# Every fourth row of one gather phase multiplied on GpSimd and summed on ScalarE

### Which function is being tuned?

```python
def peer(h, wq, sub_keys, u_tab, v_tab):
    xs = h.reshape(-1, PEER_CHUNK, D)              # chunks of 128 tokens
    def block(xc):
        ...                                        # 128 experts (8 heads x top 16) for every token: eidx, g
        a = jax.nn.gelu(jnp.einsum('chkd,cd->chk', u_tab[eidx], xc))
        return jnp.einsum('chk,chkd->cd', g * a, v_tab[eidx])
```

### What does the change do?

In the first gather stage, phase 2, the rows j = 3, 7, ..., 107 (27 of 128) are set aside: DVE skips them. POOL multiplies each by the tokens' row, read from SBUF (mixed_v), right after issuing the gather of seven rows further on, and writes the product over the row; ACT then reads the product with an activation that sums into dots. The ACT sum is put where ACT's row counter is three past the row. Row r+10 of such a row is issued after ACT's sum. All waits on rows_used count only the rows that DVE still does, and the exponent and weights of the first 112 picks wait for ACT's sums too. Rows set aside still count in the rate by which DVE's rows are put between guest work. The rest of the diff replaces r by counted(r) in other waits.

```diff
 ROWS = 10
+ASIDE, ASIDE_BEHIND = 4, 7
...
     issued = [0]
 
+    def aside(r):
+
+
+        stage, row = divmod(r, 4 * PICKS)
+        phase, j = divmod(row, PICKS)
+        return stage == 0 and phase == 2 and j % ASIDE == ASIDE - 1 and j < EARLY - 4
+
+    def asides(r):
+        return sum(aside(i) for i in range(r))
+
+    def counted(r):
+
+
+        return r - asides(r)
...
-                sp.wait_ge(rows_used.sem, gathers_ahead(n) * 4 * PICKS)
+                sp.wait_ge(rows_used.sem, counted(gathers_ahead(n) * 4 * PICKS))
...
             self.block, self.s = block, s
-            self.first = rows_used.total
...
@@ -1897,16 +1914,21 @@
             if which == 0 and j == 0 and self.row:
                 self.keep(dve, t)
             if which == 0 and j == EARLY:
-                dve.wait_ge(rows_used.sem, r)
+                dve.wait_ge(rows_used.sem, counted(r))
+                if asides(r) > asides(r - EARLY):
+                    dve.wait_ge(asides_done.sem, asides(r))
                 self.ask(dve, t, 0, EARLY)
             if which == 0 and j == EARLY + WEIGH:
                 self.weigh(dve, t, 0, EARLY, 2 * (r // (2 * PICKS)) + 1)
             if which == 1 and j == 0:
-                dve.wait_ge(rows_used.sem, r)
+                dve.wait_ge(rows_used.sem, counted(r))
             if which == 1 and j == LATE - WEIGH:
                 self.ask(dve, t, EARLY, PICKS)
             if which == 1 and j == LATE:
                 self.weigh(dve, t, EARLY, PICKS, 2 * (r // (2 * PICKS)) + 2)
+            if aside(r):
+                self.row += 1
+                return
             dve.wait_ge(gathered[r % ROWS].sem, 16 * (r // ROWS + 1))
             src, weight = row_slot(r), dots[:, j:j + 1]
             if which == 0:
@@ -1917,11 +1939,11 @@
                 if j == 0:
...
+                    dve.wait_ge(rows_used.sem, counted(r))
                     dve.scalar_tensor_tensor(out=acc, in0=part, scalar=weight, in1=acc, op0=ALU.mult, op1=ALU.add)\
                        .then_inc(rows_used.sem, 1)
                 if j == PICKS - 1:
-                    dve.wait_ge(rows_used.sem, r + 1)
+                    dve.wait_ge(rows_used.sem, counted(r + 1))
                     dve.wait_ge(pe_rows.sem, v_index(r + 1))
                     self.store(dve, t)
...
@@ -1929,6 +1951,8 @@
         def scalar_rows(self, act, stop):
 
             while self.row_act < stop:
+                if self.row_act >= 3 and aside(self.first + self.row_act - 3):
+                    self.add_up(act, self.row_act - 3)
                 t, which, j, r = self.place(self.row_act)
                 self.row_act += 1
                 if which == 0 and j == EARLY:
@@ -1939,12 +1963,19 @@
                     continue
                 n = v_index(r)
                 if j == 0:
-                    act.wait_ge(rows_used.sem, r)
+                    act.wait_ge(rows_used.sem, counted(r))
                 if j == EARLY:
-                    act.wait_ge(rows_used.sem, r - EARLY + LATE + 1)
+                    act.wait_ge(rows_used.sem, counted(r - EARLY + LATE + 1))
                 if n >= DIAGS:
                     act.wait_ge(pe_rows.sem, n - DIAGS + 1)
                 act.activation(diags[n % DIAGS], ident, ACT.Copy, scale=dots[:, j:j + 1]).then_inc(diag_ready.sem, 1)
+
+        def add_up(self, act, row):
+
+
+            t, which, j, r = self.place(row)
+            act.wait_ge(multiplied.sem, asides(r + 1))
+            act.activation(row_slot(r), row_slot(r), ACT.Copy, accum_out=dots[:, j:j + 1]).then_inc(asides_done.sem, 1)
 
         def tensor_rows(self, pe, stop, behind=0):
 
...
@@ -2006,7 +2036,10 @@
                 if which == 0 and j == 0:
                     pool.wait_ge(picked.sem, picked0 + t % 2 + 1)
                 if back >= 0:
-                    pool.wait_ge(rows_used.sem, back + 1)
+                    if aside(back):
+                        pool.wait_ge(asides_done.sem, asides(back + 1))
+                    else:
+                        pool.wait_ge(rows_used.sem, counted(back + 1))
                     if back // PICKS % 2:
                         pool.wait_ge(pe_rows.sem, v_index(back) + 1)
                 if row < ROWS and r % ROWS == ROWS - 1:
@@ -2015,6 +2048,11 @@
                     out=row_slot(r), out_offset=None, in_=tables_dram[which],
                     in_offset=bass.IndirectOffsetOnAxis(ap=picks_u[:, t, j:j + 1], axis=0),
                 ).then_inc(gathered[r % ROWS].sem, 16)
+                beside = r - ASIDE_BEHIND
+                if row >= ASIDE_BEHIND and aside(beside):
+                    pool.wait_ge(gathered[beside % ROWS].sem, 16 * (beside // ROWS + 1))
+                    pool.tensor_tensor(out=row_slot(beside), in0=row_slot(beside), in1=mixed_v[:, 2 * s + 1, :],
+                                       op=ALU.mult).then_inc(multiplied.sem, 1)
 
         with nc.Block() as block:
             work = RowWork(block, s, [gelu_row[:, PICKS * i:PICKS * i + PICKS] for i in range(6)])
```

More of the change, by code:

```diff
@@ L38 @@
 ROWS = 10
+ASIDE, ASIDE_BEHIND = 4, 7
+EARLY, LATE = PICKS - 16, 16
 DIAGS = 8
@@ L171, in build_kernel @@
     rows_used = signal("rows_used")
+    multiplied, asides_done = signal("multiplied"), signal("asides_done")
     pe_rows = signal("pe_rows")
@@ L1815, in build_kernel @@
     dots = area("dots", PICKS)
-    EARLY, LATE = PICKS - 16, 16
     BEHIND = 3
@@ L1839, in __init__ @@
             self.block, self.s = block, s
-            self.first = rows_used.total
+            self.first = 4 * PICKS * gather_count[0]
             self.count = 4 * PICKS
@@ L1959, in tensor_rows @@
                 if j == 0:
-                    pe.wait_ge(rows_used.sem, r)
+                    pe.wait_ge(rows_used.sem, counted(r))
                 pe.wait_ge(gathered[r % ROWS].sem, 16 * (r // ROWS + 1))
@@ L1997, in experts_stage @@
     def experts_stage(s, gelu_row, guests, sync=None):
-        first, picked0 = rows_used.total, 2 * gather_count[0]
-        gather_count[0] += 1
+        first, picked0 = 4 * PICKS * gather_count[0], 2 * gather_count[0]
         def gpsimd(pool):
@@ L2041, in _ @@
                     sp.wait_ge(*stored.now())
-        rows_used.total += PICKS * 4
+        gather_count[0] += 1
         gathers_done[0] += 1
```

### What did one profiled run look like?

How to read it: one execution, slowest core, us unless ns; L and a number is a source line. 1 busy time by engine, 2 the same in 40 slices (tenths; PEclk the granted TensorE clock), 3 DMA queues, 4 the chain that set the end, 5 groups by cost and what they waited for, 6 DMA issues and landing times. The chain is left out here.

```text
span 4103.7 us, 31678 instructions
## 1 busy us (share of the span) xinstructions
PE 2922.0 (71%) x8813; PEld 1507.0 (37%) x8813; DVE 2549.0 (62%) x5632; ACT 777.0 (19%) x1989; POOL 1679.1 (41%) x1721
## 2 busy tenths in 40 slices
PE   7988765758878576740677846375537899899987
PEld 3556532214532332110224633122212446465555
DVE  2656877777895678778654485887575336222532
ACT  2233201211122102200223310121012114110321
POOL 1433555654456556656652344666466200000000
PEclk9999877977889788975898966698669999999999
DMA  6544699988999999989984478999899641224122
GB/s 244 178 130 170 236 381 377 336 312 294 377 339 359 346 372 386 342 299 367 357 343 137 150 292 313 384 333 336 333 353 360 225 154 62 103 83 157 65 77 77
DMA packets 349801, 1081.29 MB, mean 263 GB/s; under 512 B 32369, under 2 KB 38973, under 8 KB 348861
## 3 DMA queue, kind: packets, MB, share of 16 engines
q0 software_dynamic: 232064, 847.35, 54.8%
q1 hardware_dynamic: 117564, 231.92, 16.2%
HBM read 1073.92 MB, written 5.24 MB: 263 GB/s over the span
## 5 line engine op out<-in xcount | busy, mean ns | idle before, releaser
L1963 PE MATMUL psum<-lent,heads 128*128 128x512 f32 x616 | 359.0, 682 | 171.6 <-ACT heads L1947 89.1
L1947 ACT ACTIVATE heads<-common,dots 128x128 f32<-128x128 f32 x768 | 280.8, 396 | 862.6 <-PE psum L1963 417.9
L2014 POOL DMA_INDIRECT lent<-in_peer_u_dram,picks_u x308 | 290.3, 942 | 237.4 <-DVE lent L1913 123.5
L1913 DVE SCALAR_TENSOR_TENSOR lent<-lent,psum 128x1024 f32<-128x1024 f32 x308 | 362.8, 1217 | 24.6 <-issue 15.2
L1060 PE MATMUL psum<-ring,turned 128*128 128x512 f32 (+2 forms) x864 | 344.0, 556 | 41.2 <-issue 21.6
L2014 POOL DMA_INDIRECT lent<-in_peer_v_dram,picks_u x308 | 301.5, 979 | 159.8 <-issue 70.3
L1064 PE MATMUL psum<-turned,ring 128*128 128x256 f32 x768 | 221.8, 431 | 126.8 <-issue 105.6
L1963 PE MATMUL psum<-turned,heads 128*128 128x512 f32 x304 | 175.5, 671 | 185.5 <-issue 142.3
L1921 DVE SCALAR_TENSOR_TENSOR psum<-lent,dots,psum 128x512 f32<-128x512 f32 x306 | 230.7, 754 | 120.5 <-DMA lent<-in_peer_v_dram,picks_u 69.5
L1480 PE MATMUL psum<-ring,turned 128*128 128x512 f32 x512 | 245.7, 642 | 67.8 <-DMA ring<-in_w_in_dram 39.1
L1963 PEld LDWEIGHTS psum<-lent,heads 128*128 128x128 f32 x616 | 105.4, 204 | 421.1 <-DMA lent<-in_peer_v_dram,picks_u 246.2
(11 more groups left out here) (323 smaller groups left out, 5225.6 us busy)
## 6 DMA issues: line engine op xcount, KB each, us to landing
ring<-in_w_in_dram SPq DMA_DIRECT2D x35, 2048.0 KB
lent<-in_w_in_dram SPq DMA_DIRECT2D x11, 2048.0 KB, 8.1
proj<-in_ada_w_dram POOLq DMA_DIRECT2D x20, 1024.0 KB, 5.6
heads<-in_ada_w_dram POOLq DMA_DIRECT2D x20, 1024.0 KB, 6.2
ring<-in_w_out_dram SPq DMA_DIRECT2D x8, 2048.0 KB
ring<-in_peer_wq_dram SPq DMA_DIRECT2D x8, 2048.0 KB
lent<-in_w_out_dram SPq DMA_DIRECT2D x6, 2048.0 KB, 7.9
lent<-in_peer_wq_dram SPq DMA_DIRECT2D x4, 2048.0 KB, 10.3
```

The lines of the kernel that those rows point to most:

```text
L1913: dve.scalar_tensor_tensor(out=src, in0=src, scalar=1.0, in1=kept_row, op0=ALU.mult, op1=ALU.mult, accum_out=weight).then_inc(rows_used.se ...
L1947: act.activation(diags[n % DIAGS], ident, ACT.Copy, scale=dots[:, j:j + 1]).then_inc(diag_ready.sem, 1)
L1963: pe.matmul(kept_row[:, 0:512], diags[n % DIAGS], row_slot(r)[:, 0:512], start=j == 0, stop=j == PICKS - 1).then_inc(pe_rows.sem, 1)
L2014: pool.indirect_dma_start(out=row_slot(r), out_offset=None, in_=tables_dram[which], in_offset=bass.IndirectOffsetOnAxis(ap=picks_u[:, t, j ...
```

### What were the times without the change?

| | |
|---|---|
| time, median of 3 runs | 4103.07 us (4088.01 to 4104.64) |
| the profiled execution's own time | 4105.48 us |
| its span in the profile | 4103.7 us |
| granted clock of PE, mean | 0.851 |
| busy: PE, DVE, POOL, ACT | 2922.0, 2549.0, 1679.1, 777.0 us |
| HBM traffic | 1081.29 MB, mean 263 GB/s |
| gather stages' software queue | 847.35 MB, 54.8% of 16 DMA engines' span |

### Did it help?

Slower: a run takes 0.75% more time than it did.

The changed kernel took 4129.09 us (median of 13 runs, 4106.35 to 4144.13) against 4102.56 us (13 runs, 4073.51 to 4115.93) before. The ratio is 1.0075, with a 95% interval of 1.0052 to 1.0098: it is slower, by about 31 us by the ratio (the two medians are 26.5 us apart). Its profiled execution took 4128.94 us, with a span of 4127.1 us and a granted clock of 0.848.

The account below looks back on a forecast made before the run. The prediction took DVE's program to set the pace of the second U phase, with DMA queues also full from 1000 to 1060 us. Its terms, 9 + 8 - 4 = 13 us saved, gave 4090 us, range 4064 to 4122.

Parts of the forecast that it names:

- What DVE's relief is worth: Second U phase: 9 us saved from 910 to 970 us, 8 us elsewhere, nearly nothing where DMA queues are full.
- the 32 us: DVE busy time removed in the second U phase: 27 rows at 1.18 us each.
- What takes it back: Second U phase: slots come free later, through POOL's added work and ACT's in-order waits; 4 us lost.
- POOL's 71 us: Second U phase: 27 multiplies added to POOL, estimated 2.6 us each, within 131 us of idle POOL time.
- A slower outcome: ACT's in-order waits keep slots from gathers: four 10 us stalls, 4130 us; chance 0.21 of slower by over 0.5%.

### Why was the prediction wrong?

It forecast 4090 us, 13 us faster, between 4064 and 4122; the kernel took 4129.09 us, 0.75% more than before. The step that failed is what takes DVE's relief back: it was put at 4 us and measured about 39. The account by cases follows. Each of the two tiles of the gather stage ends with DVE's product of its sums with a gate row; the second half is the stretch from that product of the first tile to that of the second, in one trace of each kernel; "attention" and "merge" say how far DVE's guest program is behind the kernel before (minus: ahead) when those two guests end. The guests of this phase are the attention, the merge, the output projection, the norm and the key products, in this order.

| kernel | attention, us | merge, us | second half, us | ratio to before |
|---|---|---|---|---|
| before | 0 | 0 | 457.4 | 1 |
| 27 rows off DVE, done by nobody | -6.8 | -9.2 | 440.8 | 0.9971 |
| and POOL multiplies | +5.0 | +1.9 | 452.3 | 1.0009 |
| and slots held until ACT passes | +3.8 | +13.5 | 472.5 | 1.0043 |
| and ACT sums: the change | +5.1, again +4.9 | +19.8, again +17.5 | 479.9, again 477.3 | 1.0075 twice |
| rows off DVE, ACT's part alone | -6.4 | +6.4 | 462.2 | 1.0006 |

The noise of one trace is small here: the part of the second half that no kernel touches, from the last row of the U phase on, took 183.1 to 184.7 us in all seven traces.

- **What DVE's relief is worth** was forecast as 9 us where DVE is over 90% busy and 8 us elsewhere, 17 us, and next to nothing from 1000 to 1060 us. With the rows done by nobody the second half was 16.6 us shorter and the kernel 0.29% (12 us) faster. DVE was 6.8 us ahead at 967 us of the kernel before, 9.2 at 1022 and 10.9 at 1063, and gained the rest behind that. This part was right, in its split as well: DVE's program sets the pace there, though not all of the 32 us counts.
- **What takes it back** was put at 4 us, for slots that come free later. This is the term that failed. Measured from the kernel with the rows done by nobody to the change, it is 39.1 us of the second half (36.5 us in the change's second trace), or 0.0104 of the time, 43 us. It has two causes. By the second halves the first is the larger (21.4 us against 11.5 us, each alone); by the time of the whole kernel they are alike (0.0035 and 0.0038, which the intervals do not tell apart), and taking away either one brings back the time of before.
- **The first cause: the slot of a row set aside is free only when ACT, in its order, has come to the sum.** The prediction allowed that ACT may hold a slot, but priced it within the 4 us. ACT's guest instructions wait for PE, once 16.1 us. A product ready at 1004.4 us was summed at 1021.55 us; POOL waited 15.9 us to reuse the slot, the DMA share fell to 0.00, and DVE then waited 5.1 us for a gathered row, where before none had waited. With ACT's sums left out the second half fell from 479.9 to 452.3 us and the ratio from 1.0075 to 1.0009. With only the place in ACT's order kept, and no sum in it, it was 472.5 us and 1.0043. So the held slots cost about 14 (by the ratios) to 20 us (by the second halves). The place agrees: within the merge, where ACT's long waits for PE lie, every kernel with held slots lost 9.7 to 14.7 us against before, and the two without gained 2.4 and 3.1 us. Putting the sums back costs another 5 to 13 us. How much of that is their own 31 us on ACT stays open, because POOL's products then also lengthen DVE's guest instructions by 13 to 14 us more; and the intervals of 1.0043 and 1.0075 overlap.
- **The second cause: POOL's product holds up DVE.** The prediction counted POOL's 71 us (64 us in fact, 27 x 2.36) against POOL's idle time alone, as if an engine with time to spare slowed nobody. But DVE's additions and multiplications of data in SBUF grew where they met a product: an addition of 0.71 us took 3.46 us, and in all the guest instructions grew by 34.9 us, more than the rows had freed. Without the products the growth was 0.2 us. Alone, the products cost 11.5 us of the second half, or 0.0038 of the time, and the 11.8 us by which they set DVE back are all there at the end of the attention.
- **The two seem to make each other worse.** ACT's part alone costs 21.4 us of the second half and the products alone 11.5 us, 32.9 together, but the change costs 36.5 to 39.1 us; by the ratios 14 + 16 = 30 us against 43 us, a difference of 13 us that is hardly larger than the uncertainty of the four ratios in it. With ACT's part in place the products meet more of DVE's instructions (34.9 us of growth against 16.8 us). That the shifted times of the products do this is read from the traces; no run varied those times alone.
- **A part of the held slots shows as a late load.** Before, gathers stood still until 6.5 us after a weight block of 2 MB had been asked for (987.71 and 994.17 us), and PE waited 1.29 us for it. After, ACT freed a slot earlier against the load (990.40 and 992.31 us), gathers and load shared the queues, and PE waited 7.55 us. The wait for this block was 3.40 us in the second trace of the change, 4.45 with only the place in ACT's order kept and 3.35 with ACT's part alone, but 1.44 without ACT's sums and 1.99 with the rows done by nobody. So it comes with the held slots; its size varies, and no run isolated it.
- **A slower outcome** had been named: ACT's in-order waits for guest results, four stalls of 10 us, 4130 us. That is the mechanism of the first cause, but that its figure lies within 1 us of the measured time is luck: only one stall was 10 us longer than the one at the same guest before (15.9 against 5.8 us), and a good part came from POOL's products, which it did not have. A chance of 0.21 for it was too small: ACT's waits on PE, one of 32.9 us, were among the rows that were read, and every reuse of a slot set aside had just been put behind such waits.

### What carries over to other kernels?

Work moved to an idle engine puts that engine's program order in front of whatever waits for the result: before counting its idle time as free, look at what stands ahead of the new instruction there, and release a ring slot from an engine that does not wait for others. Busy time taken from DVE and given to POOL is not free either: count DVE's tensor_tensor, scalar_tensor_tensor and tensor_scalar instructions with all data in SBUF that can meet one of POOL's, each of which may last as long as POOL's instruction. To find what a relief is worth at most, a run that leaves the moved work out is the cheapest test: here 12 us, less than either way of handing the rows over cost by itself (14 and 16 us by the same ratios).

### What did the runs show of the hardware?

A tensor_tensor of POOL on 128x1024 floats in SBUF (2.36 us) held up certain DVE instructions until it had ended, however small they were. In the changed kernel a tensor_scalar of 128x256 took up to 2.85 us instead of 0.35, and a scalar_tensor_tensor of 128x2 elements 2.91 us instead of 0.16. All that were held were tensor_tensor or scalar_tensor_tensor with both tensor inputs in SBUF, or tensor_scalar from SBUF to SBUF. Other DVE instructions on SBUF kept their length in the midst of a product: reciprocal (0.15 us), max8 (0.28), match_replace8 (0.28) and find_index8 (0.28). So did those with an input in PSUM: DVE's row products their 1.22 us, and a scalar_tensor_tensor of 128x512 its 0.68 us.

An instruction of the held kinds was held even when its record starts before the product's. In the four traces with products those that started 0.07 to 0.64 us ahead of one were all held to its end, though some would have ended before it began by the records; those that started 0.71 us ahead or more were not (0.06 us longer at most).

The issue of a gather by POOL does not hold DVE in this way: in the kernel before, all 16 tensor_scalar of 128x256 fell together with one and took 0.35 to 0.36 us, and in the kernel without POOL's products DVE's guest instructions grew by 0.2 us in all.

The Trainium skill, "Advanced Engine Details and Errata", section "VectorE Performance Modes", says that GpSimd shares the second SBUF port of VectorE, so that its instructions and VectorE's two-port ones "will interfere/block eachother". The traces agree that the two engines block each other, with the numbers above; in which mode a DVE instruction ran they do not show. The Trainium skill's "VectorE: DVE Perf Modes", section "Two Vector instructions with no wait between them", says that an instruction with two tensor inputs in SBUF reads the second through the interface shared with GpSimd, which fits the additions that were held up and the row products that were not.
